# A two-layer hybrid encoder on eight cores: the Conformer branch and the merge regrouped into two stages, with the 31-tap convolution as products of 32-by-32 blocks

### What is the reference?

```python
def hybrid_mixer(h, ...):                    # h (8, 4096, 1024), already normalised
    proj = h @ w_in                          # 1024 -> 5648
    qkv, z_a, a_lg, b_lg, cf_val, cf_glu, z_b, gate_lg = jnp.split(proj, pts, axis=-1)
    ...
    o = o_fwd + o_bwd                        # gated delta rule, both directions, 4 heads of 128
    o = o * lax.rsqrt(jnp.mean(o * o, axis=-1, keepdims=True) + EPS) * dn_norm_w
    o = o * jax.nn.silu(z_a.reshape(bsz, seq, DN_HEADS, DN_DV))
    y_a = o.reshape(bsz, seq, DN_V).astype(h.dtype) @ w_dn_out

    u = cf_val * jax.nn.sigmoid(cf_glu)                            # 512 channels
    u = depthwise_conv_centred(u, cf_conv_w) + cf_conv_b           # 31 taps
    u = jax.nn.silu(layer_norm(u, cf_ln_w, cf_ln_b))
    y_b = (u * jax.nn.silu(z_b)) @ w_cf_out

    gate = jax.nn.sigmoid(gate_lg + gate_b).reshape(bsz, seq, N_BRANCH, D_MODEL)
    y = gate[:, :, 0] * y_a + gate[:, :, 1] * y_b
    return y @ w_out

def reference(x, ...):
    for l in range(2):
        h = rms_norm(x, norm_w[l])
        x = x + hybrid_mixer(h, w_in[l], ...)
    return rms_norm(x, final_norm_w)
```

### Which lines change?

Stages D and E are replaced by a new stage D, and F is rewritten.

- The convolution works on 32-position blocks. VectorE transposes each 32 by 32 block (32 channels by 32 positions), so that positions within a block lie on partitions. For each of 32 channels of every group, three 128 by 128 matrices (m = 0 to 2) hold the taps of four channels as 32 by 32 Toeplitz blocks, and three matmuls of 128 columns give the output of those channels over all 4096 positions: 384 such matmuls in a layer in place of 992 of 512 columns. VectorE adds the bias and transposes back, and the output goes to DRAM (ucS).
- The Toeplitz blocks are read from a DRAM table (US) that is written at the start of the layer: 24 DMAs for each of 4 channel groups, each of 32 by 16 runs of 32 bf16 values (64 bytes). The matrices lie in the space of the gate weights wg, which are loaded when the last convolution is done.
- The projection of z_b and its SiLU stand in the new stage D and go to DRAM (zS). The LayerNorm and the two products after it stand in F, one tile ahead of its use. In F, the output projection of a tile follows directly on its eight chunks; yT and pat have one buffer, xt four.
- Sigmoid is computed as (1 + tanh(x/2))/2, the halves folded into weights or into the later add. The square roots on ScalarE and the reciprocals on VectorE give way to a power of -0.5 on GpSimd, also in stage A. The Ln and Exp of E give way to a power over [128, 512] in F.
- The GLU weights are loaded during stage C. In stage B, three scratch tiles share the space of another.

The core of the diff (before `...` stand other functions; stages in order: parameters, A, C, D, F):

```diff
+    for k in range(31):
+        ins = pool.tensor_single_scalar(taps[:, :, 78 - k], prmB[:, 4 * k:4 * k + 4], 0.5, ALU.mult)
...
+        d_us.inc(sp.dma_start(out=US[cc * 128:(cc + 1) * 128], in_=bc_mid(taps[:, cc, :], 32)), l, cc)
...
-            s_sq.inc(act.activation(junk[:], xb[i % 4][:], AF.Square, accum_out=sq[i % 4]), l, i)
-            s_sq.wait_ge(act, l, i)
-            s_std.inc(act.activation(rs[i % 4], sq[i % 4], AF.Sqrt, bias=EPS, scale=1.0 / DM), l, i)
+            s_sq.inc(act.activation(junk[:], xb[i % 4][:], AF.Square, scale=1.0 / 32.0, accum_out=sq[i % 4]), l, i)
...
+                s_xq.wait_ge(pool, l, i - 4)
...
+            s_std.wait_ge(pool, l, i)
+            s_rs.inc(pool.tensor_tensor(rs[i % 4], sq[i % 4], NHALF[:, 0:1], ALU.pow), l, i)
...
+        for name, wt, c0 in (('V', wbV, C_CFV), ('G', wbG, C_CFG)):
+            for c in (0, 256):
+                d_wq.inc(pool.dma_start(out=wt[:, :, c:c + 256], in_=w_in[l][:, c0 + c:c0 + c + 256].rearrange("(c p) n -> p c n", p=128)), name, l, c)
...
+                s_ors.inc(pool.tensor_tensor(q[:, 1, :], q[:, 1, :], NHALF[:], ALU.pow), l, sc - 1)
+        s_dconv.wait_ge(pool, l, 3, NTT - 1)
+        for q in range(4):
+            for c in (q * 256, 1024 + q * 256):
+                d_cast.inc(pool.dma_start(out=wg[:, :, c:c + 256], in_=w_in[l][:, C_GATE + c:C_GATE + c + 256].rearrange("(c p) n -> p c n", p=128)), 'wg', l, c)
+        for c0 in range(0, 1024, 256):
+            d_cast.inc(pool.dma_start(out=wo[:, :, c0:c0 + 256], in_=w_out[l].rearrange("(c p) n -> p c n", p=128)[:, :, c0:c0 + 256]), 'wo', l, c0)
...
+    def sp_tz(cc, half):
+        if cc == 0:
+            s_tzz.wait_ge(sp, l)
+        else:
+            s_dconv.wait_ge(sp, l, cc - 1, (half + 1) * (NTT // 2) - 1)
+        i = slice(half * 16, half * 16 + 16)
+        for q in range(4):
+            for m in range(3):
+                src = bass.AP(US.tensor, US.offset + (cc * 128 + 32 * q + 16 * half) * 4096 + 31 + 32 * m, [[127, 32], [4096, 16], [1, 32]])
+                d_tz[half].inc(sp.dma_start(out=TZ[32 * q:32 * q + 32, i, m, 32 * q:32 * q + 32], in_=src), l, cc, q, m)
...
+    def pe_conv(cc, b):
...
+        n = cc * NTT + b
+        if b % (NTT // 2) == 0:
+            for q in range(4):
+                for m in range(3):
+                    d_tz[b // (NTT // 2)].wait_ge(pe, l, cc, q, m)
...
+        for i in range(IB):
+            for m in range(3):
+                ins = pe.matmul(ps[4 + n % 2][:, i * NB:(i + 1) * NB], TZ[:, b * IB + i, m, :], Xu[cc % 2][:, b * IB + i, 2 - m:2 - m + NB], start=(m == 0), stop=(m == 2))
+        s_dconv.inc(ins, l, cc, b)
...
+        for n in range(NTT):
+            pe_vg(n)
+        for n in range(NS + 2):
+            cc, tt = divmod(n, NTT)
+            if n + NTT < NS:
+                pe_vg(n + NTT)
+            if n < NS:
+                pe_z(n)
+                if tt < NTT // 2:
+                    pe_conv(cc, 2 * tt)
+                    pe_conv(cc, 2 * tt + 1)
+            if n >= 2:
+                pe_otr(n - 2)
...
+            if n + NTT < NS:
+                act_sg(n + NTT)
+            act_osq(n)
+            act_z(n)
...
+        s_du.inc(dve.scalar_tensor_tensor(uu[n % 2][:], sg[n % 2][:], 1.0, ps[n % 2][:, 0:TW], ALU.add, ALU.mult), l, n)
+        s_du.wait_ge(dve, l, n)
...
+        s_dX.inc(dve.transpose(Xu[cc % 2][:, :, 1 + tt * 16:17 + tt * 16].rearrange("p i n -> p n i"), uu[n % 2].rearrange("p (n i) -> p n i", i=32)), l, n)
...
+        s_dY.inc(dve.tensor_tensor(Y[:, b * IB:(b + 1) * IB, :], ps[4 + n % 2].rearrange("p (i n) -> p i n", n=NB), bc_last(cbT[:, cc, b * IB:(b + 1) * IB], NB), ALU.add), l, n)
...
+        s_tzz.inc(dve.memset(TZ, 0.0), l)
+        for n in range(NTT):
+            dve_u(n)
+        for n in range(NS + 2):
+            cc, tt = divmod(n, NTT)
+            if n + NTT < NS:
+                dve_u(n + NTT)
+            if n < NS:
+                for b in (2 * tt, 2 * tt + 1):
+                    if tt < NTT // 2:
+                        dve_Y(cc, b)
+                    else:
+                        dve_ucv(cc, b - NTT)
+            if 1 <= n <= NS:
+                dve_on(n - 1)
...
+            s_ersd.inc(pool.tensor_tensor(rsd[:], rsd[:], bc_last(NHALF[:, 0], TW), ALU.pow), l, tt)
+            s_ersd.wait_ge(pool, l, tt)
...
+            s_exn.inc(pool.tensor_tensor(t1[cc % 2][:], t1[cc % 2][:], rsd[:], ALU.mult), l, tt * 4 + cc)
...
+                s_fy.inc(pool.tensor_tensor(yT[:, c, :], sg0[n % 2][:], sg1[n % 2][:], ALU.add), l, n)
+                if c in (5, 6) and tt + 1 < NTT:
+                    if c == 5:
+                        rstd(tt + 1)
+                    xn(tt + 1, (c - 5) * 2)
+                    xn(tt + 1, (c - 5) * 2 + 1)
...
+            s_hD.wait_ge(pe, l, (tt - 1) * JT - 1)
+        if tt >= 1:
+            s_exc.wait_ge(pe, l, tt * 4 - 1)
+        for cc in range(4):
+            pe.matmul(ps[6][:, 0:TW], onesLN_b[:], uc[:, cc, :], start=(cc == 0), stop=(cc == 3))
+        s_esq.wait_ge(pe, l, tt)
...
+                s_fy.wait_ge(pe, l, tt * 8 + c)
+                ins = pe.matmul(ps[4 + half][:, 0:512], yT[:, c, j * 128:(j + 1) * 128], wo[:, c, half * 512:(half + 1) * 512], start=(c == 0), stop=(c == 7))
...
             for c in range(8):
                 pe_c(tt, c)
...
+                if c < 2 and tt > 0 and not last:
+                    pe_htr(tt * JT - 2 + c)
+                if c == 4 and tt + 1 < NTT:
+                    pe_st(tt + 1)
+            for j in range(JT):
+                pe_o(tt, j)
+                if j >= 2 and not last:
+                    pe_htr(tt * JT + j - 2)
...
+            s_fsg.inc(act.activation(sgt[n % 2][:], ps[2 + g][:, 0:TW], AF.Tanh, bias=gateb(8 * g + c), scale=0.5), l, n, g)
...
+        s_emsq.inc(act.activation(rsd[:], ps[6][:, 0:TW], AF.Square), l, tt)
...
+        s_eu.inc(act.activation(t1[cc % 2][:], t1[cc % 2][:], AF.Silu, bias=lnb(cc), scale=lnw(cc)), l, tt * 4 + cc)
...
+                if tt + 1 < NTT:
+                    if c == 2:
+                        act_sqc(tt + 1)
+                    if c == 4:
+                        act_msq(tt + 1)
+                    if c >= 6:
+                        act_u(tt + 1, (c - 6) * 2)
+                        act_u(tt + 1, (c - 6) * 2 + 1)
+            for j in range(JT):
+                act_norm(tt * JT + j)
+                if j >= 2 and not last:
+                    act_h(tt * JT + j - 2)
...
+            s_fgy.inc(dve.scalar_tensor_tensor(sgt[n % 2][:], sgt[n % 2][:], 1.0, ps[g][:, 0:TW], ALU.add, ALU.mult), l, n, g)
...
+        s_evar.inc(dve.scalar_tensor_tensor(rsd[:], ps[7][:, 0:TW], EPS, rsd[:], ALU.add, ALU.subtract), l, tt)
...
+        s_exc.inc(dve.tensor_tensor(t1[cc % 2][:], uc[:, cc, :], ps[6][:, 0:TW], ALU.subtract), l, n)
...
+        s_epb.inc(dve.tensor_tensor(pbt[tt % 2][:, cc, :], t1[cc % 2][:], zt[:, cc, :], ALU.mult), l, n)
...
+            s_fxn.inc(dve.scalar_tensor_tensor(xt[i % NX][:, hh], ps[4 + half][:, 0:512], 0.5, xt[i % NX][:, hh], ALU.mult, ALU.add), l, i, half)
...
+                if tt + 1 < NTT:
+                    if c == 5:
+                        dve_var(tt + 1)
+                        dve_xc(tt + 1, 0)
+                        dve_xc(tt + 1, 1)
+                    if c == 6:
+                        dve_pb(tt + 1, 0)
+                        dve_xc(tt + 1, 2)
+                        dve_pb(tt + 1, 1)
+                        dve_xc(tt + 1, 3)
+                    if c == 7:
+                        dve_pb(tt + 1, 2)
+                        dve_pb(tt + 1, 3)
+            for j in range(JT):
+                dve_x(tt * JT + j)
+                if j >= 1:
+                    dve_norm(tt * JT + j - 1)
+                if j >= 2 and not last:
+                    dve_h(tt * JT + j - 2)
```

More of the change, by code:

```diff
@@ L373, in dve_A, with pool_A @@
                 hD(NT - 1)
+            def pool_A():
+                for i in range(NT):
+                    s_sq.wait_ge(pool, l, i)
+                    if i >= 4:
+                        s_xq.wait_ge(pool, l, i - 4)
+                    s_std.inc(pool.tensor_single_scalar(sq[i % 4], sq[i % 4], EPS, ALU.add), l, i)
+                    s_std.wait_ge(pool, l, i)
+                    s_rs.inc(pool.tensor_tensor(rs[i % 4], sq[i % 4], NHALF[:, 0:1], ALU.pow), l, i)
             def hD(i):
@@ L1258, in pool_D @@
                         d_oF.wait_ge(pool, l, sc)
                         d_oB.wait_ge(pool, l, sc)
[L1260 to L1264, removed]
@@ L1266, in sp_D @@
-            def sp_D():
[L1267 to L1280, removed]
+                        s_os.inc(pool.tensor_tensor(oF[sc % 4][:], oF[sc % 4][:], oB[sc % 3][:], ALU.add), l, sc)
@@ new lines, in pool_D @@
+                    if sc >= 1:
+                        s_osq.wait_ge(pool, l, sc - 1)
+                        if sc >= 3:
+                            s_on.wait_ge(pool, l, sc - 3)
```

(248 more changed lines are left out.)

542 lines of the change are left out of this document (189 added, 353 removed).

### What does the profiler show before the change?

How to read it: one execution, slowest core, us unless ns; L and a number is a source line. 1 busy time by engine, 2 the same in 40 slices (tenths; PEclk the granted TensorE clock), 3 DMA queues, 4 the chain that set the end, 5 groups by cost and what they waited for, 6 DMA issues and landing times.

```text
span 4833.9 us, 79134 instructions; the slowest of 8 cores (4800.2 to 4833.9 us)
## 1 busy us (share of the span) xinstructions
PE 3681.2 (76%) x24628; PEld 2055.4 (43%) x24628; DVE 2039.0 (42%) x3200; ACT 2173.8 (45%) x4223; POOL 1249.5 (26%) x1166
## 2 busy tenths in 40 slices
PE   3989677777598953988968895777775898559887
PEld 2434356655444421444433344555563343223333
DVE  5343277777511132333334424777773111323233
ACT  5564365666534243233326533666664432522222
POOL 0220144445410122111113202544443011321111
PEclk9999787888799976999989996888887999779999
DMA  6023122222342314122221231222225222041222
GB/s 162 25 64 84 55 68 68 72 76 69 86 80 60 83 31 96 49 83 73 72 54 42 66 81 51 68 80 68 73 76 97 64 66 70 24 90 61 71 87 92
DMA packets 498954, 342.47 MB, mean 71 GB/s; under 512 B 301120, under 2 KB 444922, under 8 KB 498554
## 3 DMA queue, kind: packets, MB, share of 16 engines
q1 hardware_dynamic: 433946, 305.88, 21.3%
q0 software_dynamic: 64608, 31.53, 5.4%
HBM read 242.20 MB, written 126.62 MB: 76 GB/s over the span
## 4 chain that ended last, share of the span: by engine, by line
PE 56%; ACT 14%; issue 11%; DVE 10%; DMA 7%; POOL 1%; DVEq 0%; SPq 0%; ACTq 0%; POOLq 0%
PE ps L778 10%; PE ps L473 8%; PE ps L1357 8%; PE ps L1689 5%; PE ps L1663 4%; PE ps L1668 4%; PE ps L487 2%; PE ps L1341 2%; PE ps L1345 2%; DVE cattn_u L1028 2%; PE ps L1678 1%; PE ps L1673 1%; DMA wg_u<-w_in 1%; ACT cDQ_u L944 1%; ACT cjunk_u L1302 1%
## 5 line engine op out<-in xcount | busy, mean ns | idle before, releaser
L473 PE MATMUL ps<-hT_u,wbfB_u 128*128 128x512 bf16 x2048 | 483.6, 386 | 13.4 <-DMA wbfB_u<-w_in 12.5
L1722 ACT ACTIVATE sg_u<-ps,prmA_u 128x512 f32<-128x512 f32 x256 | 174.6, 687 | 655.8 <-PE ps L1663 542.2
L1357 PE MATMUL ps<-rbu_u,dg_u 128*128 128x512 bf16 x1984 | 459.4, 390 | 0.0
L1762 DVE TENSOR_TENSOR sg_u<-ps,sg_u 128x512 f32<-128x512 f32 x256 | 175.0, 690 | 635.3 <-PE ps L1673 521.8
L1611 POOL TENSOR_TENSOR yT_u<-sg_u 128x512 bf16<-128x512 f32 x128 | 161.8, 1264 | 927.1 <-DVE sg_u L1762 927.1
L1663 PE MATMUL ps<-hT_u,wg_u 128*128 128x512 bf16 x1024 | 266.7, 408 | 174.4 <-DMA wg_u<-w_in 105.1
L473 PEld LDWEIGHTS ps<-hT_u,wbfB_u 128*128 128x128 bf16 x2048 | 199.3, 99 | 241.0 <-issue 29.7
L1357 PEld LDWEIGHTS ps<-rbu_u,dg_u 128*128 128x128 bf16 x1984 | 195.3, 100 | 236.8 <-issue 26.2
L1120 POOL TENSOR_TENSOR cA_u<-cA_u,cstb_u 128x512 bf16<-128x512 bf16 x128 | 147.5, 1152 | 569.9 <-DVE cA_u L1032 569.9
L458 POOL TENSOR_TENSOR sqB_u<-silB_u 128x512 bf16<-128x512 f32 x128 | 138.3, 1092 | 500.7 <-PE ps L494 356.7
L587 DVE CAST rbB_u<-ps 128x512 bf16<-128x512 f32 x192 | 132.8, 692 | 311.5 <-PE ps L473 311.4
(11 more groups left out here) (243 smaller groups left out, 7735.5 us busy)
## 6 DMA issues: line engine op xcount, KB each, us to landing
oS<-cob_u SPq DMA_DIRECT2D x128, 256.0 KB, 2.2
xb_u<-x SPq DMA_DIRECT2D x32, 512.0 KB, 5.3
cKt_u<-KtS SPq DMA_DIRECT2D x128, 128.0 KB, 2.4
cQt_u<-QtS SPq DMA_DIRECT2D x128, 128.0 KB, 2.6
cKtok_u<-KS SPq DMA_DIRECT2D x128, 128.0 KB, 2.6
cVtok_u<-VS SPq DMA_DIRECT2D x128, 128.0 KB, 2.6
coF_u<-oS SPq DMA_DIRECT2D x64, 256.0 KB, 3.3
coB_u<-oS SPq DMA_DIRECT2D x64, 256.0 KB, 3.4
```

Source lines behind the costliest of these rows:

```text
L473: ins = pe.matmul(ps[n % 2][:, 0:TW], wb[(cc // 4) % 2][:, c, (cc % 4) * 128:(cc % 4) * 128 + 128], hT[:, c, tt * TW:(tt + 1) * TW], start ...
L1357: ins = pe.matmul(ps[4 + n % 2][:, 0:TW], dg31[cc % 2][:, k, :], rbu[cc % 2][:, o:o + TW], start=(k == 0), stop=(k == 30))
L1722: s_fsg.inc(act.activation(sgt[n % 2][:], ps[2 + g][:, 0:TW], AF.Sigmoid, bias=gateb(8 * g + c)), l, n, g)
L1762: s_fgy.inc(dve.tensor_tensor(sgt[n % 2][:], ps[g][:, 0:TW], sgt[n % 2][:], ALU.mult), l, n, g)
```

### What were the times without the change?

| | us |
|---|---|
| median of two runs | 4869.43 (4844.08 to 4894.78) |
| the profiled execution's own time | 4835.29 |
| its span (slowest core) | 4833.9 |
| busy: TensorE | 3681.2 (76%) |
| busy: ScalarE | 2173.8 (45%) |
| busy: VectorE | 2039.0 (42%) |
| busy: GpSimd | 1249.5 (26%) |

### What did the forecast say?

TensorE was taken to bound stages D and F, the chain between engines E. Layer 1 falling from 1175 to about 820 us and layer 2 by 335 take about 690 off 4869: 4180 us, range 4070 to 4330.

### Faster or slower?

The edit cost 13.7% of the run time.

The changed kernel takes 5584.67 us (median of 11 runs; the kernel before beside it 4890.96 us, 10 runs): it is slower, by a ratio of 1.137 (95% interval 1.127 to 1.146), where 4180 us had been forecast. The profiled execution took 5506.77 us, with a span of 5504.9 us.

A forecast was written before the change was run, and what follows sets the result against it.

The forecast's parts named there:

- the price of the power: Stage F: the power over 512 elements on GpSimd, which no row prices, listed among what F pays.
- 64 us for a tile: Stage F: expected time of one tile, giving with the start 530 us against 589 before.
- the loads of the Toeplitz blocks: Stage D: slower only if packets took about 200 ns rather than 38, each group load 154 us; about 4980 us.
- a chance of 0.015 for slower: Whole kernel: chance given to a slower result, beside 0.97 for faster and 0.015 for within 2%.
- the convolution's 992 matmuls: Stage D: the convolution's 229 us of TensorE become 384 short matmuls, 38 us.
- D and E together: Stages D and E: D goes from 411 to about 290 us, and E's 175 us go.
- The 55 us a layer: Stage D: charge for Toeplitz loads, 98,304 packets of 64 bytes at 38 ns, 29 us per channel group.
- The transposes on VectorE: Stage D: two a step, about 0.7 us each; VectorE about 5 us a step against TensorE's 6 to 7.
- 20 us at the start: Stage F: time before its tiles, including a serial LayerNorm for the first tile; part of 530 us.
- 53 us wait for the gate weights: Stage F: the new F loses most of this wait.
- about 820 forecast: Layer 1: falls from 1175 us to about 820.
- 690 forecast: Both layers: about 690 us off 4869, with layer 2 gaining a little less than layer 1 (335 us).

### Why the forecast missed

The forecast was 4180 us, faster than before; the kernel took a median of 5584.67 us (5506.77 us in the profiled execution) and was slower by 13.7%.

**The failed step: the price of the power.** The change computes the LayerNorm's 1/sqrt of the variance as a power of -0.5 over [128, 512] on GpSimd, once for each of the eight tiles of the merge (stage F) in both layers. The forecast said that no row prices this power, and still put it inside 64 us for a tile, without a term of its own. It takes 81.9 us: 16 of them are 1311 us. All but the first of each layer stand between GpSimd's sixth and seventh sum of a tile, ahead of the output projection, and the chain holds them in full: a tile took 143 us. This is the main cause of the outcome, and it is shown: with a multiply in that one instruction and all else kept, the kernel took 4196.61 us; with Ln and Exp on ScalarE in its place, 4283.74 us (0.882 of before); and with the power in place of Ln and Exp in stage E of the kernel before, and nothing else of the change, that kernel took 6061.43 us. The multiply took 1.04 us on the same operands. The Trainium skill (GPSIMD Engine Reference, 3.1 Elementwise — side-by-side cycle accounting) gives about 2.6 cycles an element at 1.2 GHz for a two-input elementwise operation, an estimate of 1.1 us for 512 elements; the multiply's 1.04 us agree with it. The power in the same instruction takes 79 times the multiply's time.

**It could have been asked before.** A step without a price stood where the engine's order made every later sum of the tile wait for it. A wrong guess there is multiplied by 16. The only way to be slower that the forecast named was another step, the loads of the Toeplitz blocks; a chance of 0.015 for slower was far too small with an operation on the path that no row of the trace showed.

**The convolution and the new stage D.** The forecast took the convolution's 992 matmuls of 512 columns (229 us) down to 384 of 128 columns (38 us), and D and E together from 586 to 290 us a layer. They came to 255 us. The new convolution's matmuls took 24.2 us, VectorE's and TensorE's busy time in D 201 and 212 us. The 55 us a layer charged for the loads of the Toeplitz blocks (the matrices of the new convolution) were too much. None of the longer waits of TensorE in the new D goes back to one (who waited for whom; us in total, times, longest):

```profile
PE ps L1413 <- DVE cpat_u L1520: 31.6, 14, 6.2
PE ps L1389 <- DVE uu_u L1486: 3.9, 1, 3.9
PE ps L1389 <- SPq L198: 2.6, 1, 2.6
```

Issuing them from the sync engine still has 11.2% of that stage's chain, 29 us. Their packets were charged at 38 ns each; by the share and packets of the hardware queue on the two pages (22.0% of 16 engines' 5504.9 us for 587,034 packets, 21.3% of 4833.9 us for 433,946) the 153,088 packets that came on top took 19 ns each on average, an estimate. The transposes on VectorE were priced too low: put at 0.7 us each, they took 2.42 us on the way in (written with a stride) and 1.06 us on the way out:

```profile
L1490 DVE STREAM_TRANSPOSE Xu_u<-uu_u 128x512 bf16<-128x512 bf16 x32 | 77.6, 2424 | 3.4
...
L1507 DVE STREAM_TRANSPOSE uctD_u<-Yd_u 128x512 bf16<-128x512 bf16 x32 | 33.6, 1062 | 24.6 <-DMA ucS<-uctD_u 24.6
```

VectorE so had 6.3 us of work a step where about 5 had been forecast, and TensorE's largest wait above, 31.6 us, is for it. The stage came out under its forecast all the same; what cheaper transposes would give no run shows.

**The merge without the power.** The forecast said 64 us for a tile of F and 20 us at the start, 530 us in all. With the multiply in place of the power it was 60.1 us a tile in layer 1, 58.3 in layer 2, and F of layer 1 took 565 us: the tile was overestimated by 4 us and the start underestimated by more than 50. The chain of that kernel at the end of D and the start of F shows what was missed:

```profile
1621.16 37.52 DMA wo_u<-w_out
...
1662.01 5.81 DMA ucF_u<-ucS
1667.91 1.92 ACT sqcF_u L1752
...
1683.34 3.57 PE ps L1690 x8
```

The gate and output weights are requested only when the last convolution is done, and the fence between D and F waits for all of them (37.5 us, all 12 weight DMAs), not for the first pair; then the LayerNorm of the first tile runs alone. So F did not lose most of its 53 us wait for the gate weights, as had been forecast. In layer 1 the errors of D and F cancel: 251 + 565 = 816 us with the multiply, against about 820 forecast.

**The stages ahead of D.** The forecast put the change of stages A to C at nothing. The table of taps is now written ahead of the first load of x. Here is the kernel before, then the kernel with the multiply; L473 and L506 are the first projections of stage B, wbfB_u their weights:

```profile
15.46 7.26 DMA xb_u<-x
...
105.84 18.45 PE ps L473 x72
```

```profile
42.79 9.95 DMA xb_u<-x
...
135.83 12.44 DMA wbfB_u<-w_in
148.40 17.38 PE ps L506 x72
```

x is loaded 27 us later and the projections begin 43 us later. With the multiply, D of layer 1 begins at 1360 us where it began at 1300, and layer 2 takes 1232 us to its D where it took 1205: 87 us lost. D to F of both layers take 1601 us where they took 2329: 728 us gained, against 690 forecast, and more of them in layer 2 (369) than in layer 1 (359), where the forecast had it the other way. The sum of 641 us, off a span of 4834, gives 4193 us; the forecast took its 690 off the median of 4869. That 4180 stands so close to the 4197 us of the kernel without the power is therefore in part luck: the arithmetic of what the change saves was near, with errors that happened to offset each other, and one unpriced instruction decided the sign.

**Table loads.** The power had taken the place of Ln and Exp. In stage E of the kernel before, ScalarE spent 20.5 us a layer on loads of its function tables (16 of 1283 ns). With Ln and Exp inside the merge there are two loads a tile (32 of 1283 ns in all), and Ln and Exp share one. That agrees with the Trainium skill (ScalarE: Activation LUTs, Table sets: the hidden batching unit), which lists a set that holds both. The whole price of avoiding the power was 87 us for both layers, against 1311 us for the power.

### What carries over to other kernels?

An instruction is priced by its operation as well as by its shape: on GpSimd a power cost 79 times a multiply of the same size. Before a step moves to another engine, find a row of that engine with that operation; if none exists, bound the forecast by what it would take to turn the sign, here the forecast gain of 690 us over 16 instructions, 43 us each, and give that case a real chance. Where an engine works in order, look at what stands behind the new instruction. More buffers could have hidden only a part here: GpSimd alone was busy 102 of the 144 us of a tile, so a tile would still take 102 us or more where it takes 60 with the multiply, an estimate that leaves the kernel at about (4197 + 16 × 42 =) 4870 us, no faster than before.

### What did the runs show of the hardware?

The time of the power on GpSimd grew with the elements for each partition, beside a small fixed part. The changed kernel has it in three sizes:

```profile
L1575 POOL TENSOR_TENSOR rsdF_u<-rsdF_u,nhalf_u 128x512 f32<-128x512 f32 x16 | 1311.1, 81944 | 107.3 <-DVE rsdF_u L1814 107.3
...
L1311 POOL TENSOR_TENSOR cssq_u<-cssq_u,nhalf_u 128x4 f32<-128x4 f32 x64 | 66.4, 1037 | 10.1 <-POOL cssq_u L1309 1.2
L1584 POOL TENSOR_TENSOR ss_u<-ss_u,nhalf_u 128x1 f32<-128x1 f32 x64 | 36.4, 569 | 9.5 <-POOL ss_u L1582 0.3
```

From 1 to 4 elements it grows by 0.156 us an element ((1037 - 569)/3), and from 4 to 512 by 0.159 ((81944 - 1037)/508). The small powers, which replaced Sqrt and reciprocal in the norms, took 0.6 to 1.0 us each; what they cost the kernel was not measured by itself.

A 32-by-32 transpose of [128, 512] bf16 on VectorE took 1.06 us when it wrote to consecutive addresses and read with a stride, and 2.42 us when it wrote with one.

TensorE's granted clock fell with its idling: 0.72 of full speed over a tile of the changed F (TensorE busy 63 of 144 us), 1.00 over a tile with the multiply (59 of 60 us), and 0.55 in stage E of the kernel before with the power in place of Ln and Exp (87 of 756 us). After the powers of layer 1 the output projection ran its first 41 matmuls in 10.3 to 11.9 us, against 9.01 at the full clock. That added 1 to 3 us a tile, small beside the 81 of the instruction.
